# Decoder layer on one core: the first norm's weight as columns, and another order of the opening

### What does this kernel compute?

```python
def rmsnorm(x, g):
    xf = x.astype(jnp.float32)
    y = xf * lax.rsqrt(jnp.mean(xf * xf, axis=-1, keepdims=True) + EPS)
    return (y * g.astype(jnp.float32)).astype(x.dtype)
...
        h = rmsnorm(x, norm_mix_pre[l])
        proj = jnp.einsum('bsd,dn->bsn', h, w_in[l])
...
...
        h = rmsnorm(x, norm_ffn_pre[l])
        u = jnp.einsum('bsd,df->bsf', h, w_up[l])
        u = conv_b[l] + sum(conv_w[l, j] * up[:, j:j + S] for j in range(CONV_WIDTH))
...
```

### What was edited?

The weight of the first norm is loaded as 8 rows of 128, turned to columns by TensorE and copied to `gcols`. `first_rows` scales rows by the root alone; after the turning `first_scale` multiplies by the weight columns into `hscaled` in SBUF, from which ScalarE rounds (`h_round`) and VectorE subtracts (`first_low`). The keys' low halves are cleared after the fourth row's root. The four small tables are issued on ScalarE's queue, the fourth x tile is loaded ahead of the second weight tile, and TensorE's warm-ups, small turnings, bias products and row turnings stand in another order.

```diff
@@ -230,6 +230,7 @@
         ws = sb("ws", [P, SLOTS, 2, D], F32R)
         raw = sb("raw", [P, SLOTS, D])
         gains = sb("gains", [P, 2, D])
+        gcols = sb("gcols", [P, KT])
         ident = sb("ident", [P, P])
         rot = sb("rot", [P, 2, SEQ])
         conv = sb("conv", [P, 4 * 2 * FT])
@@ -282,6 +283,8 @@
 
         hrow = part(0, 2048).rearrange("p (r c) -> p r c", r=2)
         orow = part(2048, 2048).rearrange("p (r c) -> p r c", r=2)
+        hscaled = part(2048, 2048).rearrange("p (r k c) -> p r k c", r=2, k=KT)
+        grows = work[0:KT, 5120:5120 + P]
         junk = part(4096, 1024)
         ojunk = part(FT * SEQ, 512)
 
@@ -389,6 +392,7 @@
         raw_added = [sem(f"raw_added{s}") for s in range(RAWS)]
         gains_loaded = sem("gains_loaded")
         gains1_loaded = sem("gains1_loaded")
+        gcols_turned, gcols_ready, h_scaled = sem("gcols_turned"), sem("gcols_ready"), sem("h_scaled")
         load_granted, bias_granted = sem("load_granted"), sem("bias_granted")
         gains2_loaded = sem("gains2_loaded")
         gains3_loaded = sem("gains3_loaded")
@@ -509,16 +513,11 @@
 
             load_x(0)
             load_x(1)
-            sp.dma_start(gains[:, 0, :], norm_mix_pre[0].partition_broadcast(P)).then_inc(gains_loaded, 16)
+            sp.dma_start(grows, norm_mix_pre[0].rearrange("(k p) -> k p", p=P)).then_inc(gains_loaded, 16)
             load_turn(0, 0, 1)
             load_x(2)
+            load_x(3)
             load_turn(0, 1, 2)
-            load_x(3)
-            sp.wait_ge(const_set, 2)
-            sp.dma_start(relb[0:BUCKETS, :], rel_bias).then_inc(relb_loaded, 16)
-            sp.dma_start(oneh, onehot).then_inc(oneh_loaded, 16)
-            sp.dma_start(convrows[:, 0:3, :], conv_w[0].rearrange("j (t p) -> t j p", p=P)).then_inc(taps_loaded, 16)
-            sp.dma_start(convrows[:, 3, :], conv_b[0].rearrange("(t p) -> t p", p=P)).then_inc(cbias_loaded, 16)
             load_turn(0, 2, 4)
             sp.dma_start(rot[:], rotary).then_inc(rot_loaded, 16)
             sp.dma_start(gains[:, 1, :], norm_mix_post[0].partition_broadcast(P)).then_inc(gains1_loaded, 16)
@@ -575,9 +574,6 @@
             pool.affine_select(out=ident[:], in_=ident[:], compare_op=ALU.not_equal, fill=1.0, base=0,
                                pattern=[[-1, P]], channel_multiplier=1).then_inc(ident_set, 1)
             pool.wait_ge(ident_set, 2)
-            for low in (klA, klR):
-                nc.gpsimd.memset(low.bitcast(F32), 0.0).then_inc(low_cleared, 1)
-
             def row_rstd(t, src):
 
                 nc.gpsimd.tensor_scalar(meansq[:, t:t + 1], src, 1.0 / D, EPS, ALU.mult, ALU.add).then_inc(ms_done, 1)
@@ -609,6 +605,8 @@
             split_lo(0)
             x_rstd(2)
             x_rstd(3)
+            for low in (klA, klR):
+                nc.gpsimd.memset(low.bitcast(F32), 0.0).then_inc(low_cleared, 1)
 
             pool.wait_ge(bvec_ready, 2)
             pool.dma_start(bias_dram[:, :], bvec[:]).then_inc(bvec_stored, 16)
@@ -635,6 +633,7 @@
                     pool.wait_ge(signal, 2 * i + h + 1)
 
             pool.wait_ge(w_lo_pool, POOL_TO)
+            pool.wait_ge(low_cleared, 2)
             for i in range(PAIRS):
                 if i:
                     pool.wait_ge(a_biased, 8 * i)
@@ -699,7 +698,7 @@
                 pe.wait_ge(h_rows, t + 1)
                 for half in range(2):
                     if t == 3:
-                        pe.wait_ge(h_lo, 2)
+                        pe.wait_ge(h_scaled, 2)
                     for k in range(4):
                         c = (4 * half + k) * P
                         ins = nc.tensor.transpose(bank[banks[half]][:, k * P:(k + 1) * P],
@@ -866,11 +865,14 @@
                         moba_turn(i, u - 2)
 
             pe.wait_ge(ident_set, 2)
-            warm(22)
+            warm(14)
+            pe.wait_ge(gains_loaded, 16)
+            nc.tensor.transpose(bank[1][:, 0:KT], grows, ident[0:KT, 0:KT]).then_inc(gcols_turned, 1)
+            warm(10)
             turn_rows(0)
             warm(2)
             turn_rows(1)
-            warm(8)
+            warm(2)
 
             def term(n, p, part, first, last):
 
@@ -881,6 +883,19 @@
                                 p, first and k == 0, last and k == KT - 1)
                 return ins
 
+            pe.wait_ge(taps_loaded, 16)
+            pe.wait_ge(cbias_loaded, 16)
+            pe.wait_ge(h_scaled, 4)
+            for j in range(4):
+                ins = nc.tensor.transpose(bank[4][:, j * 2 * FT:(j + 1) * 2 * FT], convrows[:, j, :],
+                                          ident[0:2 * FT, 0:2 * FT])
+            ins.then_inc(conv_turned, 1)
+            pe.wait_ge(relb_loaded, 16)
+            pe.wait_ge(oneh_loaded, 16)
+            pe.wait_ge(const_set, 2)
+            for b, at, lo, hi in ((5, 0, 0, 512), (4, 256, 512, VEC)):
+                ins = nc.tensor.matmul(bank[b][0:HEADS, at:at + hi - lo], relb[:], oneh[:, lo:hi], start=True, stop=True)
+            ins.then_inc(bvec_made, 1)
             pe.wait_ge(h_hi, 4)
             pe.wait_ge(w_hi, 1)
             term(0, 0, FRONT, True, False)
@@ -889,26 +904,14 @@
             pe.wait_ge(w_lo_pool, 1)
             term(0, 2, FRONT, False, True)
             turn_rows(2)
+            turn_rows(3)
             pe.wait_ge(w_hi, 2)
+            pe.wait_ge(gcols_ready, 1)
             term(1, 0, FRONT, True, False)
             term(1, 1, FRONT, False, False)
-            turn_rows(3)
             pe.wait_ge(w_lo, 1)
             term(1, 2, FRONT, False, True)
 
-            pe.wait_ge(taps_loaded, 16)
-            pe.wait_ge(cbias_loaded, 16)
-            for j in range(4):
-                ins = nc.tensor.transpose(bank[4][:, j * 2 * FT:(j + 1) * 2 * FT], convrows[:, j, :],
-                                          ident[0:2 * FT, 0:2 * FT])
-            ins.then_inc(conv_turned, 1)
-            pe.wait_ge(relb_loaded, 16)
-            pe.wait_ge(oneh_loaded, 16)
-            pe.wait_ge(const_set, 2)
-            pe.wait_ge(h_lo, 6)
-            for b, lo, hi in ((5, 0, 512), (6, 512, VEC)):
-                ins = nc.tensor.matmul(bank[b][0:HEADS, 0:hi - lo], relb[:], oneh[:, lo:hi], start=True, stop=True)
-            ins.then_inc(bvec_made, 1)
             pe.wait_ge(h_hi, 2 * ST)
             term(0, 0, BACK, True, False)
             term(0, 2, BACK, False, False)
@@ -1129,16 +1132,28 @@
                 act.wait_ge(x_loaded[s], 16)
                 row_squares(s)
 
+            def h_round(t, half):
+                act.wait_ge(h_scaled, 2 * t + half + 1)
+                nc.scalar.activation(hT[:, 0, 4 * half:4 * half + 4, t * P:(t + 1) * P],
+                                     hscaled[:, t % 2, 4 * half:4 * half + 4, :], ACT.Copy).then_inc(h_hi, 1)
+
+            act.dma_start(relb[0:BUCKETS, :], rel_bias).then_inc(relb_loaded, 16)
+            act.dma_start(oneh, onehot).then_inc(oneh_loaded, 16)
+            act.dma_start(convrows[:, 0:3, :], conv_w[0].rearrange("j (t p) -> t j p", p=P)).then_inc(taps_loaded, 16)
+            act.dma_start(convrows[:, 3, :], conv_b[0].rearrange("(t p) -> t p", p=P)).then_inc(cbias_loaded, 16)
             x_in(0)
             x_in(1)
+            h_round(0, 0)
             split_hi(0)
-            h_evacuate(0)
-            h_evacuate(1)
+            h_round(0, 1)
+            h_round(1, 0)
+            h_round(1, 1)
             x_in(2)
+            x_in(3)
             split_hi(1)
-            x_in(3)
-            h_evacuate(2)
-            h_evacuate(3)
+            for t in (2, 3):
+                h_round(t, 0)
+                h_round(t, 1)
             split_hi(2)
             act.wait_ge(conv_turned, 1)
             taps, turned = [ap.rearrange("p (j t) -> p j t", j=4) for ap in (conv[:], bank[4][:, 0:8 * FT])]
@@ -1147,8 +1162,8 @@
             nc.scalar.activation(taps[:, 0:3, negated], turned[:, 0:3, negated], ACT.Copy, scale=-1.0).then_inc(conv_ready, 1)
             nc.scalar.activation(taps[:, 3, negated], turned[:, 3, negated], ACT.Copy).then_inc(conv_ready, 1)
             act.wait_ge(bvec_made, 1)
-            for b, lo, hi in ((5, 0, 512), (6, 512, VEC)):
-                nc.scalar.activation(bvec[:, lo:hi], bank[b][0:HEADS, 0:hi - lo], ACT.Copy, scale=8.0).then_inc(bvec_ready, 1)
+            for b, at, lo, hi in ((5, 0, 0, 512), (4, 256, 512, VEC)):
+                nc.scalar.activation(bvec[:, lo:hi], bank[b][0:HEADS, at:at + hi - lo], ACT.Copy, scale=8.0).then_inc(bvec_ready, 1)
 
             def stack_hi(src, keys, queries, side, signal):
 
@@ -1548,16 +1563,50 @@
                                             f32(hT[:, 0, 4 * half:4 * half + 4, s * P:(s + 1) * P]),
                                             ALU.subtract).then_inc(h_lo, 1)
 
-            dve.wait_ge(gains_loaded, 16)
-            normed_rows(0)
-            normed_rows(1)
-            h_low(0)
-            h_low(1)
-            normed_rows(2)
-            split_lo(1)
```

(47 more changed lines are left out.)

### What did one profiled run look like?

How to read it: one execution, slowest core, us unless ns; L and a number is a source line. 1 busy time by engine, 2 the same in 40 slices (tenths; PEclk the granted TensorE clock), 3 DMA queues, 4 the chain that set the end, 5 groups by cost and what they waited for, 6 DMA issues and landing times.

```text
span 619.2 us, 9966 instructions
## 1 busy us (share of the span) xinstructions
PE 606.9 (98%) x3710; PEld 532.1 (86%) x3710; DVE 473.9 (77%) x678; ACT 365.0 (59%) x571; POOL 143.9 (23%) x145
## 2 busy tenths in 40 slices
PE   8999999999999999999999999999999999899996
PEld 8888778778787877889989999999999988688885
DVE  3657548656855885978975598888999898999886
ACT  5558338536743853773844566666667655766661
POOL 4313103111310302312021222222222223422213
PEclk9999999999999999999999999999999999899999
DMA  9834223322422254681477988998899879996933
GB/s 275 241 105 127 80 69 103 102 67 68 135 68 68 102 193 157 190 242 35 103 168 145 179 169 163 218 185 177 151 224 192 174 145 180 165 223 168 238 93 136
DMA packets 87785, 93.27 MB, mean 151 GB/s; under 512 B 3049, under 2 KB 72345, under 8 KB 87746
## 3 DMA queue, kind: packets, MB, share of 16 engines
q0 software_dynamic: 26352, 35.15, 33.7%
q1 hardware_dynamic: 61394, 57.59, 29.3%
HBM read 90.62 MB, written 2.12 MB: 150 GB/s over the span
## 4 chain that ended last, share of the span: by engine, by line
PE 84%; DVE 8%; POOL 2%; issue 2%; ACT 2%; DMA 1%; DVEq 0%; SPq 0%; POOLq 0%; ACTq 0%
PE bank L694 75%; PE bank L774 1%; PE bank L836 1%; DVE ws L1940 1%; PE bank L705 1%; DMA gains<-in_norm_mix_pre_dram 1%; POOL grstd L622 1%; PE bank L825 1%; DVE xs L1648 1%; PE bank L765 1%; PE bank L764 1%; POOL work L626 1%; PE bank L815 1%; PE bank L814 1%; DVE work L1818 1%
## 5 line engine op out<-in xcount | busy, mean ns | idle before, releaser
L694 PE MATMUL bank<-hT,ws 128*128 128x256 f32 (+1 forms) x1656 | 295.3, 332 | 0.7 <-DVE work L1626 0.6
L694 PEld LDWEIGHTS bank<-hT,ws 128*128 128x128 f32 x1656 | 245.8, 190 | 28.2 <-issue 2.5
L694 PE MATMUL bank<-yT,ws 128*128 128x256 f32 x864 | 106.8, 283 | 0.0
L694 PEld LDWEIGHTS bank<-yT,ws 128*128 128x128 f32 x864 | 105.2, 192 | 0.2
L694 PE MATMUL bank<-ws,yT 128*128 128x512 f32 x366 | 88.0, 396 | 2.3 <-DVE yT L1916 2.3
L694 PEld LDWEIGHTS bank<-ws,yT 128*128 128x128 f32 x366 | 68.9, 191 | 17.0 <-issue 3.1
L1367 ACT ACTIVATE ws<-raw 128x1024 fp32r<-128x1024 f32 x46 | 48.7, 1059 | 46.1 <-PE bank L694 46.1
L1824 DVE TENSOR_TENSOR ws<-raw,ws 128x1024 fp32r<-128x1024 f32 x46 | 56.1, 1220 | 15.2 <-ACT ws L1367 15.2
L1528 DVE TENSOR_TENSOR ws<-raw,ws 128x1024 fp32r<-128x1024 f32 x47 | 57.5, 1224 | 5.8 <-ACT ws L1105 5.4
L669 POOL DMA_DIRECT2D raw<-in_w_up_dram x27 | 34.7, 1284 | 108.1 <-DVE ws L1824 103.6
L1105 ACT ACTIVATE ws<-raw 128x1024 fp32r<-128x1024 f32 x48 | 50.7, 1058 | 14.8 <-PE bank L694 10.8
(11 more groups left out here) (174 smaller groups left out, 793.5 us busy)
## 6 DMA issues: line engine op xcount, KB each, us to landing
raw<-in_w_in_dram SPq DMA_DIRECT2D x28, 512.0 KB, 4.1
raw<-in_w_up_dram POOLq DMA_DIRECT2D x27, 512.0 KB, 6.5
raw<-in_w_up_dram SPq DMA_DIRECT2D x23, 512.0 KB, 5.9
raw<-in_w_out_dram SPq DMA_DIRECT2D x16, 512.0 KB, 3.3
late<-in_w_up_dram SPq DMA_DIRECT2D x12, 512.0 KB, 6.0
raw<-in_w_down_dram POOLq DMA_DIRECT2D x12, 512.0 KB, 7.0
late<-in_w_up_dram POOLq DMA_DIRECT2D x9, 512.0 KB, 6.2
raw<-in_w_down_dram SPq DMA_DIRECT2D x9, 512.0 KB, 4.5
```

Source lines behind the costliest of these rows:

```text
L694: return nc.tensor.matmul(dst, st, mv, start=start, stop=stop, skip_group_check=onto)
```

### How fast was the old version?

| what | value |
|---|---|
| time, median of 3 runs | 621.19 us (619.86 to 623.62) |
| span of the profiled execution | 619.2 us |
| TensorE (PE) busy | 606.9 us, 98% |
| VectorE (DVE) busy | 473.9 us, 77% |
| ScalarE (ACT) busy | 365.0 us, 59% |
| GpSimd (POOL) busy | 143.9 us, 23% |
| granted TensorE clock | 9 tenths or more in nearly all slices |

### What was predicted before the run?

It took the opening as the bound, with TensorE 98% busy behind it. Gains of 0.6 and 1.5 us less 1.2 us gave about 0.9 us gained: 620.2 us, range 618.0 to 622.8 us.

### Did it help?

The kernel now needs 0.57% more time.

| | before | after |
|---|---|---|
| time, median of 20 runs | 620.99 us (619.86 to 623.63) | 624.82 us (623.07 to 626.16) |
| ratio after to before | | 1.0057, 95% interval 1.0046 to 1.0068 |
| span of the profiled execution | 619.2 us | 623.8 us |
| start of the long run of 80 products | 23.14 us | 26.38 us |

The change makes the kernel slower by 0.57%: 3.5 us by the ratio, 3.8 us by the medians. The time lies outside the range that was predicted.

What follows compares the result with a forecast made beforehand.

Steps and rivals of the forecast that it cites:

- Bound of the opening: Opening before the long run at 23.14 us: only an earlier start or less work before it can gain; TensorE 98% busy after.
- Removing the broadcast: At the first turning: without the 512 KB load, it starts at about 9.0 to 9.3 us against 9.79 us, gaining 0.6 us.
- Small turnings and bias products moved ahead into filler: Ahead of the first products: they fill a stretch where 16 warm-up records took 1.95 us, worth up to 1.5 us.
- Added on VectorE: Opening: four scalings, about 0.62 us each, and rounding waits delay first products by about 0.5 to 1 us, low parts as much.
- Clearing of the low keys: On GpSimd, done late in the opening: claimed to stand off the path; no size given.
- The strongest way to the other side: Opening: VectorE limits both halves, its eight scalings (5.0 us) come undiluted before the low parts, time about 623 us.

### Why was the prediction wrong?

**The main cause.** The kernel got slower because the columns lengthen VectorE's part of the opening, and TensorE waits for it. With the columns alone put into the kernel before, the time was 0.88% longer (0.68% to 1.08%); the whole change costs 0.57%. With the columns undone, the small turnings put back and the rest kept, the loss fell to 0.28%. The four low parts of the first two row tiles, for which the products wait, were ready at 14.48 us before and at 18.08 us after. The chain is: rows scaled, turned, scaled again (0.68 us each), then the low parts, the first of which took 1.98 us instead of 0.68 us. Of the 3.60 us, 0.47 us is a later first turning, 0.74 us a longer way from it to the second turning, 1.07 us the scalings behind that one, and 1.32 us the longer low parts.

**Bound of the opening: right.** The prediction said that only an earlier start of the long run of 80 products, or less work before it, could help, since TensorE is 98% busy behind it. It held in the other direction: the run started 3.24 us later, and in the profiled executions the kernel was 3.3 us behind at 38 us, 3.9 us behind from 210 us until 530 us, and 4.6 us behind at the end. Nothing downstream gave the delay back.

**Removing the broadcast, 0.6 us gained at the first turning: missed in size and sign in the profiled run.** The prediction let VectorE start about 2 us earlier. It started at 8.11 us instead of 8.45 us, since its first instruction now waits for the weight that TensorE turns behind 28 warm-up records. That alone held nothing up: the rows were scaled by 8.86 us. But the warm-up, which had ended before the rows were ready, is now what the turning waits for, and its length is not fixed: the same 28 warm-up records took 4.74 to 5.99 us in five kernels, and the first turning began at 8.99 to 10.26 us (9.79 us before). In three of the five it began at 8.99 to 9.31 us, which is what the prediction gave (9.0 to 9.3 us); in the profiled run of the changed kernel it was the latest. In the kernel before, TensorE stood idle for 1.01 us ahead of the first turning, so a warm-up that is longer by up to that is hidden behind the load of the weight.

**Small turnings and bias products moved ahead into filler, worth up to 1.5 us: partly given back.** The work took 1.5 us in its new place, from 14.51 to 16.02 us. The high parts that the products need were there at 15.02 us, so 1.0 us of it held the first products up, and the wait of 0.90 us for the low parts behind them was left without anything to fill it. With this work set between the first eight products and the low parts, the long run started at 24.62 us instead of 26.38 us (0.5 us of that from a shorter warm-up), and the time was 0.43% over that of before (0.30% to 0.56%), which its interval does not part from 0.57% (0.46% to 0.68%).

**Added on VectorE, "about 0.5 to 1 us" for the first products and "by as much" for the low parts: the step that failed.** The sum took 1.2 us for it, more than its own 0.5 to 1 us, and that was still far too little. The first products started 2.3 us later, 0.76 us more than the 1.51 us of small work that now stands ahead of them. The low parts ended 3.6 us later. With the columns alone the long run of 80 products started 3.31 us later, where the terms of the prediction for them (0.6 us gained, 1.2 us lost) give 0.6 us. Three things were left out. First, the second tile's rows stand behind the first scaling on VectorE, so the second turning began 2.12 us behind the first instead of 1.38 us. Second, the low parts themselves were taken to cost no more than before, 2.48 us for four, when one of their inputs lay in PSUM and a subtraction on GpSimd at the same time did not hold them up. After the change both lie in SBUF, and the first of them started while GpSimd was subtracting for a weight, from 13.36 to 15.72 us. That subtraction came 1.8 us later than before the change, since ScalarE now rounds the first weight behind the first rows' high part, at 12.23 us instead of 10.42 us. With that subtraction held back, the four took 2.49 us instead of 3.80 us; the same thing then happened to a scaling of rows, which took 4.60 us instead of 0.75 us against the subtraction and the clearing of the keys, and the kernel became 1.22% slower than before. The Trainium skill's page "SBUF — State Buffer", section "Who interferes with whom", says that a VectorE instruction with two SBUF inputs contends with a GpSimd instruction that reads SBUF, and that with one in a 2-port mode whoever issues first gets the shared ports for its whole instruction, while the other is blocked. The trace agrees: both long instructions ended 0.54 us after GpSimd's work had ended. Third, the idle time of 0.90 us came with a granted clock of 0.50 (1.2 GHz) up to 21.00 us, and 16 products took 3.43 us instead of the 2.18 us that they took with four products more in the gap. With that gap filled, the stretch from the first products to the long run was 0.64 us shorter, and the time 0.53% over that of before, which can't be told from the 0.57%. With the columns alone the granted clock stayed at 1.00 through a wait of 1.85 us, and the long run was as late. So the clock is a follower of the wait, not the main cause. Ten of the 20 timed runs of the changed kernel kept a mean clock of 0.995 or 0.996, and their median is 623.9 us, still 2.9 us over that of before.

**Clearing of the low keys "off the path": half right.** Alone with the other loads, it cost nothing that can be measured (0.10%, -0.04% to 0.24%). But it moved into the time in which VectorE scales rows 2 and 3: one scaling took 1.41 us instead of 0.75 us in the changed kernel.

**The strongest way to the other side, VectorE as the limit and 623 us:** this is the way it went, with 624.8 us. The prediction added eight scalings of 5.0 us ahead of the low parts; only four stood ahead of the first four low parts, and the contention with GpSimd was not in it. It was also left outside the stated range, which ended at 622.8 us, because the chain of VectorE was added up by its durations and not followed in order against TensorE's waits and GpSimd's work.

**What stays open.** What the contention with GpSimd costs in time by itself is not shown: the one run that took it away from the low parts put it on a scaling of rows. With the columns undone 1.7 us are left. Of that, 0.5 us stood at the long run: rows 3 are turned right after rows 2, and TensorE waited 0.79 us for them. A further 0.6 us came between 67 and 190 us, about 0.2 us in each of three like stretches in which TensorE multiplies keys and queries between products of the projection. These are windows of the first of them (us, busy time and instructions of TensorE, its operand load, VectorE, ScalarE and GpSimd, granted clock, transfers), before the change and with the columns undone:

```profile
67.00:84.00 17.00, 17.00 (x81) 14.26 (x80) 9.99 (x15) 5.89 (x9) 2.49 (x3) 1.00 0.11 32
```

```profile
67.55:84.70 17.15, 17.15 (x81) 14.24 (x80) 9.99 (x15) 5.86 (x9) 2.50 (x3) 1.00 0.11 32
```

TensorE has no idle time in either; 81 products take 0.15 us more. The same growth shows in the changed kernel and in every kernel made from it, and with the columns alone, and not with the loads and the clearing alone. Those that grow all have the new tile of weight columns and its semaphores allocated, used or not, and 24 warm-up products at the start instead of 22; whether the allocation is the cause was not tested. The other 0.6 us of the 1.7 us is not placed.

### What carries over to other kernels?

- When an operand of a VectorE instruction moves from PSUM to SBUF, or an instruction gets into a faster form, look at what GpSimd does in that time. Here a wait behind GpSimd made 0.68 us into 1.98 us, and 0.75 us into 4.60 us.
- Saving a load helps only down to the next thing that ends the wait. Here it was the warm-up of TensorE, whose length differed between executions. Work put on the engine that feeds the critical one costs its time there and, beyond that, holds up what queues behind it: here 1.07 us and 0.74 us of the delay.
- Filler and small products are worth most exactly where the critical engine waits; moved ahead of work whose inputs come sooner, they hold it up and leave the wait bare.

### What did the runs show of the hardware?

- A VectorE scaling of 128x1024 float32 within SBUF took 0.74 to 0.75 us, the form before, with the weight as a second tensor, 1.28 us, and a `TENSOR_TENSOR` of that size (the low part of a weight) 1.21 to 1.22 us in the opening. The Trainium skill's page "VectorE: DVE Perf Modes", section "The perf-mode tier table", gives a twofold mode to `tensor_scalar` on float32 in SBUF and none to `tensor_tensor`; the trace agrees in the direction, with 0.75 us against 1.22 us. The faster form could be held up by GpSimd (4.60 us).
- A VectorE instruction that waited for GpSimd did not always get in between two GpSimd instructions that followed each other. With GpSimd's subtraction held back, it stayed held through the subtraction to 20.10 us and both clearings to 21.88 us, and ended at 22.42 us. With the gap of TensorE filled, it was held through both clearings and took 2.31 us. In the changed kernel it got in between the two: it took 1.41 us, and the second clearing took 1.49 us instead of 0.95 us.
- In the changed kernel the granted clock fell from 1.00 to 0.50 (2.4 to 1.2 GHz) at 17.6 us, in an idle time of TensorE of 0.90 us that followed idle times of 0.64 and 0.59 us and the small products; with the gap filled it stayed at 1.00. With the columns alone it stayed at 1.00 through an idle time of 1.85 us, and with GpSimd's subtraction held back it fell in one of 4.22 us. So the length of an idle time did not by itself tell whether the clock fell. Of the 20 timed runs of the changed kernel, ten had a mean clock of 0.995 or 0.996 and a median of 623.9 us, and ten had 0.992 or 0.993 and a median of 625.5 us; only one was profiled, so that the others lost clock in the same place is not shown. The profiled executions before and after the change both have half clock once more, for 3.4 us from about 531 and 536 us on.
- The records of the warm-up products on TensorE started 213 ns apart at first and 112 ns apart later. The step came at 7.3 us in the changed kernel and at 5.6 us in the kernel before, and between 4.7 and 7.8 us in the eight kernels profiled, with the first product at 1.85 us in each. That accounts for the difference in the length of the warm-up. The profile shows the granted clock as 1.00 there all the time, so a step of the clock is likely by the ratio but not shown.
